# One late weight fill of an expert stream sent as eleven row-sliced transfers instead of one

## The chip, the cores and the metric

The kernel runs on one core of a Trainium2 chip. The metric is the device time of one execution in microseconds, and the lower one is the better.

## What is computed

One decoder layer on 256 tokens of width 1024: a mixer (attention beside a gated convolution), a cross-attention to a memory of 256 rows, then a mixture of experts, and a last RMSNorm. The change lies in the mixture of experts, which in the reference is this (cut):

```python
logits = (xt @ w_router + b_router).astype(jnp.float32)
top_v, top_e = lax.top_k(logits, TOP_K)          # 4 of 32 experts for each token
gate = jax.nn.softmax(top_v, axis=-1)
...
def expert_block(args):
    tok, e = args
    xb = xt[tok]
    gu = xb @ w_gate_up[e] + b_gate_up[e]        # 1024 x 2048
    g, u = gu[:, :D_FF], gu[:, D_FF:]
    g = jnp.minimum(g, SWIGLU_LIMIT)
    u = jnp.clip(u, -SWIGLU_LIMIT, SWIGLU_LIMIT)
    hmid = (u + 1.0) * (g * jax.nn.sigmoid(SWIGLU_ALPHA * g))
    return hmid @ w_down[e] + b_down[e]          # 1024 x 1024
```

All weights are float32. Each of the 32 experts has 8 MB of `w_gate_up` and 4 MB of `w_down`, and each is read once.

## The kernel before

The weights of the experts go through a ring of ten SBUF slots (`RING = 10`) of 2 MB each, 128 partitions by 4096 floats. A **fill** is one transfer of 2 MB into one slot: four fills of an expert carry `w_gate_up` (256 rows of the matrix each), two carry `w_down` (512 rows each), so there are 6 x 32 = 192 fills, numbered 0 to 191 by `fill_no`. Fill n goes to slot n modulo 10. In each fill every partition gets one contiguous run of 16 KB from memory; such a run of one partition is called a **row** here.

SyncE (SP) issues all fills, in the order of the list `STREAM`, in the loop of L478 to L516. Before it issues fill n it waits until TensorE has finished with fill n - 10 (`sp.wait_ge(freed, n - RING + 1)`, L509). L476 is the line of `fill`, which sends a whole fill as one DMA that increments the slot's semaphore `arrived[slot]` by 16. Only fill 191, the last, is sent in two halves (L513 and L514), the second on a semaphore of its own, `ld_last`.

TensorE waits for each fill with `pe.wait_ge(arrived[ring_slot(k, j)], ring_at(k, j))`, where `ring_at` says what the slot's semaphore has counted by then: 16 for each fill that the slot has held.

The last two experts, `A_EXP` = 30 and `B_EXP` = 31, are interleaved. Their fills come in this order: 180 to 183 the gate-up of A, 184 to 187 the gate-up of B, 188 and 189 the down of A, 190 and 191 the down of B. TensorE's program for them (L2187 to L2219) is: the gate-up of A and of B (`gate_up`, L2047), the down product of A on fill 188 (`down`, L2056), the transposes of B's hidden rows, the down product of A on fill 189, that of B on fill 190, the scatter of A's result to the tokens (`scatter`, L2076), the down product of B on the two halves of fill 191, and the scatter of B. Behind that come ScalarE and VectorE with the last norm (L964, L1533, L1534) and two stores of the result (L521).

After the fills SP issues one more load, the gain row of the last norm (L518), once `freed` has reached 186.

The transfers run on the core's 16 DMA engines. The name of a tile in the profile (R, A, QK, XM, XMT) is that of the SBUF tensor in which the slot lies.

Of the kernel before, what the change touches and what calls it, by code (L numbers as in the profile page):

```python
# [13 lines left out]
P = 128  # L14
# [19 lines left out]
RING = 10  # L34
FILLS = 6
GU_FILLS = 4
# [23 lines left out]
def trunk(nc, x, mem, positions, g_mix_norm, w_mix_in, cmp_pos_k, cmp_pos_v, cmp_w1_k, cmp_b1_k,  # L60
# [4 lines left out]
    with ctx:  # L65
# [3 lines left out]
        def sem(name):  # L69
            return ctx.enter_context(nc.semaphore(name))  # L70
# [175 lines left out]
        ring = [R_slot[0], R_slot[2], R_slot[1], R_slot[3], QK[:, :], XM[:, :], R_slot[4], A[:, 0:4096], R_slot[5], XMT[:, :]]  # L246
# [107 lines left out]
        arrived = [sem(f"arrived{i}") for i in range(RING)]  # L354
# [37 lines left out]
        A_EXP, B_EXP = E - 2, E - 1  # L392

        def fill_no(k, j):

            if k < A_EXP:
                return FILLS * k + j
            if j < GU_FILLS:
                return FILLS * A_EXP + (k - A_EXP) * GU_FILLS + j
            return FILLS * A_EXP + 2 * GU_FILLS + (k - A_EXP) * (FILLS - GU_FILLS) + j - GU_FILLS  # L400

        def ring_slot(k, j):
            return fill_no(k, j) % RING

        def ring_at(k, j):
            return 16 * (fill_no(k, j) // RING + 1)

        LAST_TWO = ([(A_EXP, j) for j in range(GU_FILLS)] + [(B_EXP, j) for j in range(GU_FILLS)]
                    + [(A_EXP, j) for j in range(GU_FILLS, FILLS)] + [(B_EXP, j) for j in range(GU_FILLS, FILLS)])
# [3 lines left out]
        def spare_slot(j):  # L413
            return 2 + j % SPARE

        with nc.Block() as block:
# [3 lines left out]
            def _(sp):  # L420
# [10 lines left out]
                for r, v in rows:  # L431
                    n = v.shape[0] // P
# [36 lines left out]
                def fill(e, j, slot):  # L469

                    if j < GU_FILLS:
                        src = w_gate_up[0, e, j * 2 * P:(j + 1) * 2 * P, :].rearrange("o (p c) n -> p (o c n)", c=2)
                    else:
                        f = (j - GU_FILLS) * 4 * P
                        src = w_down[0, e, f:f + 4 * P, :].rearrange("o (p c) n -> p (o c n)", c=4)
                    return sp.dma_start(ring[slot], src)  # L476

                for n, (k, j) in enumerate(STREAM):  # L478
                    if n == FILLS * A_EXP + 2:
                        sp.wait_ge(dve_flg, 1)  # L480
                        more = sp.value_load(flg[0:1, 1:2], min_val=0, max_val=1)
                        with sp.If(more > 0):
                            with sp.Fori(0, ROUNDS - 1) as r:
                                on = sp.value_load(flg[0:1, bass.ds(r + 1, 1)], min_val=0, max_val=1)
                                with sp.If(on > 0):
                                    with sp.Fori(0, E) as e:
                                        for i in range(FILLS):
                                            sp.wait_ge(g_freed, r * (E * FILLS) + e * FILLS + i + 1)
                                            fill(bass.ds(e, 1), i, spare_slot(i)).then_inc(g_arr[i % SPARE], 16)
                            sp.wait_ge(g_done, 1)  # L490
                    if n == 2:
                        sp.wait_ge(pe_two, TWO["q", 1])
                        for part in range(3):
                            sp.dma_start(b_raw[part * E:(part + 1) * E, 0:2 * FF], b_gate_up[0]).then_inc(ld_bias, 16)
                            sp.dma_start(b_raw[part * E:(part + 1) * E, 2 * FF:BW], b_down[0]).then_inc(ld_bias, 16)
                    if n == 4:
                        sp.wait_ge(pe_s2, T)
                    if n == 5:
                        sp.wait_ge(pe_two, TWO["oT", 1])
                    if n == 6:  # L500
                        sp.wait_ge(pe_xo, 3)
                    if n == 7:
                        sp.wait_ge(act_part, 3)
                    if n == 8:
                        sp.wait_ge(pe_xo, 4)
                    if n == 9:
                        sp.wait_ge(pe_lg, T)
                    if n >= RING:
                        sp.wait_ge(freed, n - RING + 1)  # L509
                    if n == FILLS * E - 1:  # L510
                        f = (j - GU_FILLS) * 4 * P
                        halves = w_down[0, k:k + 1, f:f + 4 * P, :].rearrange("o (p h c) n -> p h (o c n)", h=2, c=2)
                        sp.dma_start(ring[ring_slot(k, j)][:, 0:2 * D], halves[:, 0]).then_inc(arrived[ring_slot(k, j)], 16)  # L513
                        sp.dma_start(ring[ring_slot(k, j)][:, 2 * D:4 * D], halves[:, 1]).then_inc(ld_last, 16)  # L514
                    else:
                        fill(slice(k, k + 1), j, ring_slot(k, j)).then_inc(arrived[ring_slot(k, j)], 16)  # L516
                sp.wait_ge(freed, FILLS * A_EXP + GU_FILLS + 2)
# [67 lines left out]
            def _(act):  # L585
# [19 lines left out]
                def row_high(kc):  # L605
                    act.wait_ge(ld_row[ROW_GROUP[kc][0]], 16 * ROW_GROUP[kc][1])
                    if kc >= ROWB:
                        act.wait_ge(pe_rk, kc - ROWB + 1)
                    base, _, at = ROW_AT[kc]
                    for n, w in ((0, BANK), (1, BANK), (2, ROWC - 2 * BANK)):  # L610
                        nc.scalar.copy(row_hi[kc % ROWB][:, n * BANK:n * BANK + w], base[:, at + n * BANK:at + n * BANK + w]
                                       ).then_inc(act_rhi, 1)
# [926 lines left out]
            def _(pe):  # L1539
# [28 lines left out]
                def rows(kc):  # L1568
                    pe.wait_ge(dve_xlo, kc + 1)
                    _, part, at = ROW_AT[kc]  # L1570
                    for n, w in ((0, BANK), (1, BANK), (2, ROWC - 2 * BANK)):
                        pe.wait_ge(dve_rlo, 3 * kc + n + 1)
                        for t in range(T):
                            tok = slice(t * P, (t + 1) * P)
                            last = split_mm(bank(4 * t + n)[:, 0:w], x_hi[:, kc, tok], x_lo[:, kc, tok],
                                            row_hi[kc % ROWB][:, n * BANK:n * BANK + w], part[:, at + n * BANK:at + n * BANK + w], kc)
                    last.then_inc(pe_rk, 1)
                    return last
# [508 lines left out]
                def expert(k):  # L2087
# [7 lines left out]
                    for j in range(GU_FILLS):  # L2095
                        pe.wait_ge(arrived[ring_slot(k, j)], ring_at(k, j))
                        gate_up(j, xgT, ring[ring_slot(k, j)]).then_inc(freed, 1)
# [23 lines left out]
                    for i in range(FILLS - GU_FILLS):  # L2121
                        j = GU_FILLS + i
                        pe.wait_ge(arrived[ring_slot(k, j)], ring_at(k, j))
                        down(i, ring[ring_slot(k, j)]).then_inc(freed, 1)
# [41 lines left out]
                def gate_up_all(k):  # L2166
                    pe.wait_ge(m_bsel, k + 1)
                    pe.wait_ge(m_sTc, k)
                    bias(G_BANK, 0, bsel)
                    pe.wait_ge(m_xg, k + 1)  # L2170
                    bias(U_BANK, FF, bsel)
                    for j in range(GU_FILLS):
                        pe.wait_ge(arrived[ring_slot(k, j)], ring_at(k, j))
                        gate_up(j, xgT, ring[ring_slot(k, j)]).then_inc(freed, 1)
# [65 lines left out]
```

## Time and profile before

| | us |
|---|---|
| median of 3 runs | 1193.21 (1192.57 to 1193.85) |
| the profiled execution, whole time | 1193.11 |
| its span, first to last instruction | 1191.4 |
| TensorE (PE) busy | 1120.4 (94%) |
| VectorE (DVE) busy | 319.4 (27%) |
| ScalarE (ACT) busy | 233.5 (20%) |
| GpSimd (POOL) busy | 36.3 (3%) |
| DMA: 445.50 MB, mean | 374 GB/s |

The whole time is 1.7 us more than the span; what lies around the span is not seen by the profile. PE's busy time is that of pipelined matrix products, and the profile's model of their ends is rough. A wait is given with the one that released it last. The chain of waits goes back from the last instruction, at each step to what released it; the table of windows cuts the execution into stretches and gives for each the busy time of the engines, the granted clock and how much of the 16 DMA engines' time was in use (1.00 is all of them).

### The profile page before, as it was taken

The page shows a single profiled execution, that of the slowest core. Times are in us where ns is not written, and L with a number is a line of the kernel's source. Part 1 is how long each engine was busy: PE and PEld are TensorE (multiplying, and loading weights), DVE is VectorE, ACT ScalarE, POOL GpSimd, SP SyncE. Part 2 cuts the span into 40 slices and gives each one's busy share as a digit, 9 for nine tenths or more (in the row PEclk, how much of TensorE's full clock was granted, in tenths as well). Part 3 has the DMA queues.
Part 4 walks back from the last instruction along what each step waited for, and adds up shares of the span by engine and source line. Part 5 has one row for each costly group of instructions (what it writes and reads, how often), then busy time and mean ns, then how long its engine had stood idle before and what let it go on. Part 6 is the DMA issues. An engine that isn't in the chain of part 4 may idle for free.

```text
span 1191.4 us, 12868 instructions
## 1 busy us (share of the span) xinstructions
PE 1120.4 (94%) x5476; PEld 504.1 (42%) x5477; DVE 319.4 (27%) x717; ACT 233.5 (20%) x460; POOL 36.3 (3%) x35
## 2 busy tenths in 40 slices
PE   8999999999999999999999999999999989999897
PEld 7887668753333333333333333333333333333342
DVE  5787665233111111221111111111111111111111
ACT  6585555341000000100000000000000000000002
POOL 0000230220000000000000000000000000000000
PEclk9999999999999999999999999999999999999999
DMA  9915336778999999999999999999999999999995
GB/s 360 349 48 190 93 142 265 268 274 352 427 429 426 427 430 426 428 427 427 427 429 427 427 427 429 427 427 428 428 426 429 427 427 429 427 427 428 427 427 215
DMA packets 44298, 445.50 MB, mean 374 GB/s; under 512 B 6064, under 2 KB 10256, under 8 KB 19440
## 3 DMA queue, kind: packets, MB, share of 16 engines
q1 hardware_dynamic: 42496, 444.38, 89.5%
q8 instruction: 44, 0.72, 0.2%
q10 hardware_dynamic: 1744, 0.28, 0.1%
q14 instruction: 14, 0.11, 0.0%
HBM read 443.60 MB, written 1.05 MB: 373 GB/s over the span
## 4 chain that ended last, share of the span: by engine, by line
PE 59%; DMA 36%; DVE 2%; ACT 2%; issue 0%; SPq 0%; DVEq 0%; ACTq 0%
PE ps L2047 17%; DMA R<-in_w_gate_up 14%; PE ps L2056 13%; DMA XM<-in_w_gate_up 7%; DMA A<-in_w_gate_up 7%; PE ps L1544 4%; PE ps L2076 4%; DMA XMT<-in_w_gate_up 4%; DMA R<-in_w_down 3%; PE ps L1564 3%; PE ps L2023 3%; PE ps L1566 3%; PE ps L1565 3%; PE ps L1907 2%; PE ps L1800 1%; PE ps L2038 1%
## 5 line engine op out<-in xcount | busy, mean ns | idle before, releaser
L2047 PE MATMUL ps<-R,convT 128*64 128x512 f32 x1232 | 275.1, 594 | 20.0 <-DMA R<-in_w_gate_up 20.0
L1447 DVE TENSOR_SCALAR A<-ps 128x512 f32<-128x512 f32 x30 | 20.8, 692 | 648.9 <-PE ps L2047 648.9
L2047 PEld LDWEIGHTS ps<-R,convT 128*64 128x64 f32 x1232 | 88.0, 136 | 191.5 <-issue 142.6
L2056 PE MATMUL ps<-R,A 128*64 128x512 f32 x624 | 138.6, 592 | 1.3 <-DMA R<-in_w_down 1.3
L918 ACT ACTIVATE A<-A 128x512 f32<-128x512 f32 x30 | 18.9, 630 | 474.7 <-DVE A L1447 474.7
L2056 PEld LDWEIGHTS ps<-R,A 128*64 128x64 f32 x624 | 43.8, 136 | 79.7 <-issue 77.3
L2076 PE MATMUL ps<-A,convT 64*128 64x512 f32 x248 | 61.6, 615 | 0.7 <-ACT A L925 0.7
L925 ACT COPY A<-ps 128x512 f32<-128x512 f32 x30 | 17.6, 586 | 221.3 <-PE ps L2056 221.3
L2023 PE MATMUL ps<-H,convT 128*64 128x512 f32 x256 | 60.6, 592 | 0.0
L2047 PE MATMUL ps<-A,convT 128*64 128x512 f32 x208 | 47.0, 594 | 5.9 <-DMA A<-in_w_gate_up 5.9
L2047 PE MATMUL ps<-QK,convT 128*64 128x512 f32 x208 | 48.2, 606 | 3.2 <-DMA QK<-in_w_gate_up 3.2
L2047 PE MATMUL ps<-XM,convT 128*64 128x512 f32 x208 | 47.0, 594 | 3.7 <-DMA XM<-in_w_gate_up 3.7
L2038 PE MATMUL ps<-A,MK 96*64 96x512 bf16 x192 | 32.9, 393 | 15.4 <-ACT A L923 13.7
L2047 PE MATMUL ps<-XMT,convT 128*64 128x512 f32 x192 | 43.4, 594 | 3.7 <-DMA XMT<-in_w_gate_up 3.7
L1544 PEld LDWEIGHTS ps<-ident,A 128*128 128x128 f32 x272 | 35.3, 205 | 26.5 <-issue 22.5
L1544 PE MATMUL ps<-ident,A 128*128 128x128 f32 x272 | 41.6, 295 | 1.4 <-ACT A L914 0.7
L2076 PEld LDWEIGHTS ps<-A,convT 64*128 64x128 f32 x248 | 21.3, 186 | 40.5 <-issue 38.9
L1411 DVE TENSOR_TENSOR convT<-ps,prm 128x512 f32<-128x512 f32 x32 | 22.1, 692 | 46.8 <-PE ps L1544 46.8
L1566 PE MATMUL ps<-R_p,XM_p 128*128 128x512 f32 (+1 forms) x90 | 33.9, 376 | 0.0
L2023 PEld LDWEIGHTS ps<-H,convT 128*64 128x64 f32 x256 | 18.7, 137 | 35.7 <-issue 35.0
L923 ACT COPY A<-ps 128x512 f32<-128x512 f32 x30 | 17.6, 587 | 74.2 <-PE ps L1544 74.2
L1565 PE MATMUL ps<-R_p,XMT_p 128*128 128x512 f32 x80 | 31.1, 389 | 0.0
(323 smaller groups left out, 1244.6 us busy)
## 6 DMA issues: line engine op xcount, KB each, us to landing
R<-in_w_gate_up SPq DMA_DIRECT2D x77, 2048.0 KB, 40.8
R<-in_w_down SPq DMA_DIRECT2D x38, 2048.0 KB, 42.6
A<-in_w_gate_up SPq DMA_DIRECT2D x13, 2048.0 KB, 42.2
QK<-in_w_gate_up SPq DMA_DIRECT2D x13, 2048.0 KB, 41.4
XM<-in_w_gate_up SPq DMA_DIRECT2D x13, 2048.0 KB, 42.9
XMT<-in_w_gate_up SPq DMA_DIRECT2D x12, 2048.0 KB, 42.2
XMT<-in_w_down SPq DMA_DIRECT2D x7, 2048.0 KB, 44.6
QK<-in_w_down SPq DMA_DIRECT2D x6, 2048.0 KB, 38.0
```

The costliest lines, as they stand in the source:

```text
L1411: return V.tensor_tensor(dst, bank(U_BANK).rearrange("p (m n) -> p m n", m=KC), prm[:, R_XG:R_XG + KC].unsqueeze(2).to_broadcast([P, KC, S ...
L1447: V.tensor_scalar(gcl, bank(G_BANK), LIM, None, ALU.min).then_inc(m_gcl, 1)
L1544: return nc.tensor.transpose(dst, src, ident[0:k, 0:k])
L1564: mm(o, hi, whi, start=(kc == 0), stop=False)
L1565: mm(o, lo, whi, start=False, stop=False)
L1566: return mm(o, hi, wlo, start=False, stop=(kc == KC - 1))
L1907: last = mm(bank(4 * t + 2 + n), lhs(c), w(c, n), start=(c == 0), stop=(c == KC - 1))
L2023: last = mm(bank(X_BANK)[s * SLOTS:(s + 1) * SLOTS, :], sel[:, t, :], H[:, t, s * BANK:(s + 1) * BANK], start=(t == 0), stop=(t == 1), ski ...
L2038: last = mm(bank(b)[s * SLOTS:(s + 1) * SLOTS, :], which, b_prt[:, at + s * BANK:at + (s + 1) * BANK], start=True, stop=False, skip_group_ ...
L2047: last = mm(bank(b)[s * SLOTS:(s + 1) * SLOTS, :], xg[:, 4 * (j % 2) + 2 * c + j // 2, :], w[:, c * 2 * FF + at + s * BANK:c * 2 * FF + at ...
L2056: last = mm(bank(o)[s * SLOTS:(s + 1) * SLOTS, :], h[:, c, i * SLOTS:(i + 1) * SLOTS], w[:, c * D + s * BANK:c * D + (s + 1) * BANK], star ...
L2076: last = mm(bank(Y_BANK + 2 * t + s), selT[s * SLOTS:(s + 1) * SLOTS, t * P:(t + 1) * P], orow[s * SLOTS:(s + 1) * SLOTS, :], start=False, ...
```

## The change

Fill 186, the third gate-up fill of the last expert, is named `SHIFT` and is no longer one DMA of 128 rows. It becomes one DMA of its first 48 rows and ten DMAs of eight rows each, all issued by SP in a run, and each adds 16 to the slot's semaphore. `ring_at` adds the ten further increments for that fill. The bytes, their places in SBUF and all other instructions are the same. No later fill uses the slot.

```diff
+        SHIFT, EVEN_ROWS, ROWS_8 = FILLS * A_EXP + GU_FILLS + 2, 48, 8
+
         def ring_at(k, j):
-            return 16 * (fill_no(k, j) // RING + 1)
+            extra = (P - EVEN_ROWS) // ROWS_8 if fill_no(k, j) == SHIFT else 0
+            return 16 * (fill_no(k, j) // RING + 1 + extra)
...
+                    elif n == SHIFT:
+                        src = w_gate_up[0, k:k + 1, j * 2 * P:(j + 1) * 2 * P, :].rearrange("o (p c) n -> p (o c n)", c=2)
+                        sp.dma_start(ring[ring_slot(k, j)][0:EVEN_ROWS], src[0:EVEN_ROWS]).then_inc(arrived[ring_slot(k, j)], 16)
+                        for p in range(EVEN_ROWS, P, ROWS_8):
+                            sp.dma_start(ring[ring_slot(k, j)][p:p + ROWS_8], src[p:p + ROWS_8]).then_inc(arrived[ring_slot(k, j)], 16)
                     else:
                         fill(slice(k, k + 1), j, ring_slot(k, j)).then_inc(arrived[ring_slot(k, j)], 16)
```

SP's queue before, from fill 184 to the first half of fill 191 (the shape behind a name is partitions by floats):

```order
L476 DMA QK<-in_w_gate_up 128x4096
L476 DMA XM<-in_w_gate_up 128x4096
L476 DMA R<-in_w_gate_up 128x4096
L476 DMA A<-in_w_gate_up 128x4096
L476 DMA R<-in_w_down 128x4096
L476 DMA XMT<-in_w_down 128x4096
L476 DMA R<-in_w_down 128x4096
L513 DMA R<-in_w_down 128x2048
```

and the same stretch of SP's queue in the changed kernel (its L479 is L476 of before):

```order
L479 DMA QK<-in_w_gate_up 128x4096
L479 DMA XM<-in_w_gate_up 128x4096
L520 DMA R<-in_w_gate_up 48x4096
L522 DMA R<-in_w_gate_up 8x4096 x10
L479 DMA A<-in_w_gate_up 128x4096
L479 DMA R<-in_w_down 128x4096
L479 DMA XMT<-in_w_down 128x4096
L479 DMA R<-in_w_down 128x4096
L516 DMA R<-in_w_down 128x2048
```

The third DMA of the first list has become the third and fourth rows of the second, eleven DMAs in all. Nothing else has moved, on SP or on another engine.

## Rows read from the trace of the kernel before

**Rows 1.** Chain of waits, last part: start us, us, what.

```profile
1131.59 41.16 DMA R<-in_w_down
...
1172.88 3.65 PE ps L2056 x16
1176.54 1.92 PE ps L2076 x8
1178.46 3.61 PE ps L2056 x16
```

**Rows 2.** Waits of PE from 1113 us to the end: total us, times, longest.

```profile
PE ps L2056 <- DMA R<-in_w_down: 1.3, 1, 1.3
```

**Rows 3.** PE and PEld timeline: start us, us, engine line, tiles, count [idle before].

```profile
1163.16 0.26 PEld L2056 LDWEIGHTS ps<-R,A 128*64 128x64 f32 x4 [0.60 <-DMA R<-in_w_down]
...
1167.94 3.61 PE L2056 MATMUL ps<-XMT,A 128*64 128x512 f32 x16
```

**Rows 4.** DMA issues: fill 188, fill 190, first half and both halves of 191.

```profile
R<-in_w_down SPq DMA_DIRECT2D x1, 2048.0 KB, 41.6
...
R<-in_w_down SPq DMA_DIRECT2D x1, 2048.0 KB, 41.2
...
R<-in_w_down SPq DMA_DIRECT2D x1, 1024.0 KB, 40.0
...
R<-in_w_down SPq DMA_DIRECT2D x2, 1024.0 KB, 41.1
```

**Rows 5.** Windows: span, PE, PEld, DVE, ACT, POOL busy, PEclk, DMA share, GB/s.

```profile
800.00:1100.00 300.00, 273.51 (x1302) 94.71 (x1300) 48.46 (x110) 24.27 (x41) 0.00 (x0) 1.00 1.01 428
...
1170.00:1171.00 1.00, 1.00 (x8) 0.29 (x4) 0.00 (x0) 0.00 (x0) 0.00 (x0) 1.00 0.85 352
1171.00:1172.00 1.00, 0.56 (x4) 0.00 (x0) 0.00 (x0) 0.40 (x1) 0.00 (x0) 1.00 0.74 299
1172.00:1173.00 1.00, 0.12 (x2) 0.15 (x4) 0.00 (x0) 0.19 (x1) 0.00 (x0) 1.00 0.53 221
1173.00:1174.00 1.00, 1.00 (x6) 0.43 (x7) 0.00 (x0) 0.00 (x0) 0.00 (x0) 1.00 0.53 221
1174.00:1174.50 0.50, 0.50 (x4) 0.17 (x2) 0.00 (x0) 0.00 (x0) 0.00 (x0) 1.00 0.62 262
1174.50:1175.00 0.50, 0.50 (x4) 0.17 (x2) 0.00 (x0) 0.00 (x0) 0.00 (x0) 1.00 0.47 197
...
1176.00:1177.00 1.00, 1.00 (x6) 0.30 (x4) 0.00 (x0) 0.00 (x0) 0.00 (x0) 1.00 0.46 188
1177.00:1178.00 1.00, 1.00 (x8) 0.39 (x4) 0.00 (x0) 0.00 (x0) 0.00 (x0) 1.00 0.14 57
1178.00:1179.00 1.00, 1.00 (x8) 0.33 (x6) 0.00 (x0) 0.00 (x0) 0.00 (x0) 1.00 0.03 12
```

**Rows 6.** DMA queues of the page: packets, MB, share of 16 engines' span.

```profile
q8 instruction: 44, 0.72, 0.2%
```

**Rows 7.** SP timeline: two early eight-row transfers, then fills 186 to 188 and 191.

```profile
7.25 1.39 SPq L433 DMA_DIRECT2D prm_rows<-in_g_mix_norm  x1
...
9.39 0.34 SPq L433 DMA_DIRECT2D prm_rows<-in_g_mem_norm  x1
...
1107.28 0.33 SPq L476 DMA_DIRECT2D R<-in_w_gate_up  x1
1112.17 1.13 SPq L476 DMA_DIRECT2D A<-in_w_gate_up  x1
1121.49 0.33 SPq L476 DMA_DIRECT2D R<-in_w_down  x1
...
1135.19 0.33 SPq L513 DMA_DIRECT2D R<-in_w_down  x1
1135.57 1.00 SPq L514 DMA_DIRECT2D R<-in_w_down  x1
```

## Prediction

> **What bounds the kernel now.** I read the table of windows first. From 800 to 1100 us the 16 DMA engines are full, share 1.01 at 428 GB/s [rows 5]: in the expert stage the weights' way in sets the pace, not TensorE, though PE is busy 94% of the span. So the end is set by when the last fills land and what TensorE still has to do then. The chain of waits shows that place: the DMA of fill 190, issued at 1131.59 us, lands at 1131.59 + 41.16 = 1172.75; PE starts on it at 1172.88, and from there the down product, the scatter and the last down product follow without a gap [rows 1]. The list of PE's waits says how much of that is waiting: 1.3 us, once [rows 2]. The timeline agrees: PE's product before it begins at 1167.94 and takes 3.61, so it is done at 1171.55, 1.33 before 1172.88 [rows 1, 3]. From 1113 us on no other wait of PE for a load stands in that list. There is a smaller one in the weight loads: 0.60 us before fill 188's first one at 1163.16, where the regular gap in that row of loads is 0.28; fill 188 lands at 1121.49 + 41.6 = 1163.09 [rows 3, 4, 7]. So some 0.3 us are lost there too.
>
> Then I read how the stream ends. The share falls to 0.85 and 0.74 in the two stretches from 1170 to 1172, stands at 0.53 from 1172 to 1174, is 0.47 behind 1174.5 and 0.46 up to 1177, then 0.14 and 0.03 [rows 5]. With 16 engines: some seven run dry between 1170 and 1172, a straggler of theirs near 1174.5, and the other eight work on to 1177 and, the last of them, almost to 1179. Half of the engines end about 6 us ahead of the other half, though every transfer gives all the same rows. A fill has landed when its last engine is through, so the late half sets every landing of the tail. What makes it late is probably the fetching of instructions, the only other traffic in the stage: 44 packets, 0.2% of 16 engines' span [rows 6]. That is 0.002 x 16 x 1191.4 = 38 us of engine time, or 4.8 us each if eight engines carry it, the size of the lag; spread over all 16 it would make no half late.
>
> **The change, part by part.** One row is 16 KB; an engine moves 428 / 16 = 26.75 GB/s [rows 5], so a row takes 0.61 us. Fill 186 now gives each engine 8 rows. The 48 rows give each 3. If an eight-row transfer gives one row to each of eight engines, always the same, the ten give those eight 10 rows more: 13 on eight engines, 3 on the others, 5 rows up and 5 down, that is 3.06 us later on one half and 3.06 earlier on the other, in everything behind fill 186. The sum of the bytes and of the engine time is the same.
>
> The Trainium skill ("DMA: Bandwidth & Descriptors", the section on why a DMA increments its semaphore by 16) says that such a DMA takes the largest number of engines up to 16 that divides the rows on both sides, on this path the lowest-numbered ones. No row here names the engines.
>
> I take it that the eight are the early ones. The views don't show engines; followed packet by packet through the trace's record, the engine of the first instruction packet lacks the run of small packets that the early eight-row parameter loads leave on the engines they use. That is one packet, so a chance stays for the other way.
>
> *Landings.* The late half's last engine, near 1178.9, comes to 1175.8. The early straggler, near 1174.5, goes to 1177.5, and is now the last: the tail ends 1.4 us earlier, not 3.06. For fill 190 the same step gives 1172.75 - 1.4 = 1171.35. Bounds: 3.06 earlier, if the straggler gets no rows; 0.9, if it ends half a microsecond later than I read it in windows of that width.
>
> *PE.* It can start on fill 190 at 1171.55, or 0.3 earlier if the lost time at fill 188 goes too (that fill would land at 1161.7), unless VectorE's chain ahead of the transposes keeps it. With 0.13 from landing to start (1172.75 to 1172.88), the start is between 1171.48 and 1171.55: the gain is 1.33 to 1.40. However early the fill lands, more than 1.33 + 0.32 = 1.65 can't come out, because then PE is busy without a break. Bounds 0.9 and 1.65; I take 1.35.
>
> *Behind it.* All of the rest of the chain shifts along if fill 191 doesn't become the wait. Its first half lands at 1135.19 + 40.0 = 1175.19; the second, by the median of the two (41.1), at 1135.57 + 42.2 = 1177.8 [rows 4, 7]. Both come 1.4 earlier, to 1173.8 and 1176.4; PE wants them at 1178.46 - 1.35 = 1177.1 and half a product (1.8) later. Slack stays.
>
> *SP.* Ten more issues. An eight-row issue took 0.34 us in the quick case and 1.39 in the slow one [rows 7]: 3.4 to 13.9 us more behind 1107.28. The next fill was issued at 1112.17, held by `freed`, so 3.4 us is hidden and 13.9 puts fill 187 some 9 us late into the queue. That costs nothing as long as the engines have work: fills take 40 us from issue to landing [rows 4], of which their own bytes are 4.9. The cover is that queue of eight fills; without it, each late microsecond would be one of the end. Fill 186 itself may land with its straggler but is used only after the two fills ahead of it, and PE has no load wait there. The added wait value of `ring_at` costs no instruction.
>
> *Sum.* 1193.11 - 1.35 = 1191.76 for the profiled execution (its span, 1191.4, and 1.7 around it, unchanged). The median of the runs is 0.10 above it, so 1191.8 to 1191.9; I say **1191.8**.
>
> **The rivals.** *The eight-row transfers fall on the late half* (slower). Then fill 190 lands 3.06 us later, PE starts at 1175.94, and the second half of fill 191 at 1180.9 isn't late for PE, which gets there after 1181.5. All 3.06 go to the end: 1196.2. It decides with which half takes the rows, at any amount of shift. For it: no view names the half. Against it: the packet record, above.
>
> *Nothing shifts*, because a row of 16 KB is cut and an eight-row transfer is spread over all 16 after all. Then every engine keeps its bytes: 1193.2. Against it: the lists of SP's queue carry eight rows as the first dimension.
>
> *Each small transfer costs its engines a pause.* The halves of fill 191 land 1177.8 - 1175.2 = 2.6 us apart, and their bytes take 1.049 MB / 428 GB/s = 2.45, so up to 0.13 us might lie between two transfers, rounding included [rows 4, 5, 7]. Ten times that is 1.3 us on the early half, whose straggler would then bring fill 190 to 1172.7: the gain is gone, 1193.2. Against it: the share of the stage is full, though a transfer ends on each engine every 4.9 us.
>
> The Trainium skill goes further (same page, "Anatomy of one DMA" and "Rules for kernel authors"): about 2 us fixed for each DMA, so small ones should be put together. Paid one after the other, ten would be 20 us here and the time some 1212 us; the full share and the 2.6 us between the two halves speak against that reading, since the fixed part of one lies beside the bytes of another. I give it 0.01.
>
> **How the numbers follow.** 0.2% of 1193.2 is 2.4 us, about what a measurement of this kernel can tell from no change. The forecast has 0.80: 1191.8, between 1191.5 and 1192.3 by its bounds. A pause or no shift: 0.04 each, at 1193.2. The late half: 0.08, at 1196.2, and 0.01 for the fixed cost above. Something unseen that gives more than 2.4: 0.03, since PE's wait caps what I see at 1.65. So faster 0.03, same 0.88 (0.80, 0.04 and 0.04), slower 0.09. The runs of before spread 0.64 to either side of their median. The low end is 1193.21 - 1.65 - 0.64 = 1190.9, the high end the cases without a gain with part of that spread, 1193.5; outside lie the late half and little else.
>
> **What would show it.** In the changed profile: the share falls late and steeply, no long stretch near 0.5 before the end, the last bytes near 1177.5; PE's wait of 1.3 us for `in_w_down` gone or under 0.1; fill 190's landing near 1171.3; eleven issues on SP from 1107.3, and PE's chain from fill 190 on the same in length. I am wrong if the half-full stretch is longer (12 us rather than 6: the late half), as long as before (no shift), or if the wait is gone and the time still stands.

## The result and the profile after

The changed kernel is slower: 1209.07 us in the median of four runs (1208.12 to 1209.58) against 1193.53 of the kernel before (four runs, 1192.57 to 1193.95). The ratio is 1.0131, with an interval of 1.0115 to 1.0147. The profiled execution took 1209.58 us, with a span of 1207.8, which is 16.47 us more than that of before (1193.11). In the lines of TensorE's work, 8 is to be added in the changed kernel: `gate_up` is L2055, `down` L2064.

PE's waits for loads after 1113 us in the changed kernel (columns as in [rows 2]) answer to the one row there:

```profile
PE ps L2055 <- DMA R<-in_w_gate_up: 13.4, 1, 13.4
PE ps L2055 <- DMA XM<-in_w_gate_up: 2.6, 1, 2.6
PE ps L2064 <- DMA R<-in_w_down: 1.3, 1, 1.3
```

The wait that was to go, 1.3 us for fill 190, is still there. Two new ones have come ahead of it: 13.4 us for fill 186, the fill that was cut up, and 2.6 us for fill 185, which was not touched. PE's timeline (columns as in [rows 3]) gives their places, first in the kernel before, from fill 184 (QK) to fill 187 (A), where all four were there in time:

```profile
1148.30 4.84 PE L2047 MATMUL ps<-QK,convT 128*64 128x512 f32 x16
1152.96 3.61 PE L2047 MATMUL ps<-XM,convT 128*64 128x512 f32 x16
1156.40 3.61 PE L2047 MATMUL ps<-R,convT 128*64 128x512 f32 x16
1159.83 3.61 PE L2047 MATMUL ps<-A,convT 128*64 128x512 f32 x16
```

and then in the changed one:

```profile
1146.71 3.63 PE L2055 MATMUL ps<-QK,convT 128*64 128x512 f32 x16
1152.92 3.65 PE L2055 MATMUL ps<-XM,convT 128*64 128x512 f32 x16 [2.58 <-DMA XM<-in_w_gate_up]
1169.94 6.47 PE L2055 MATMUL ps<-R,convT 128*64 128x512 f32 x16 [13.37 <-DMA R<-in_w_gate_up]
1176.24 3.60 PE L2055 MATMUL ps<-A,convT 128*64 128x512 f32 x16
...
1189.35 3.65 PE L2064 MATMUL ps<-R,A 128*64 128x512 f32 x16 [1.30 <-DMA R<-in_w_down]
```

The product on fill 190 starts at 1189.35 instead of 1172.88 [rows 3], 16.47 later, which is the whole difference of the two executions. Its parts: 2.58 and 13.37 of waiting; 2.87 because the 16 products on fill 186 run slowly (the next product starts 6.30 after them, 3.43 in the kernel before); less 2.62, by which PE came to fill 185 sooner in this execution (1152.92 - 2.58 against 1152.96). That is 16.20; the other 0.27 lies in the small differences between. The 2.62 are not the change's doing. In this execution PE was 1.59 ahead at fill 184 already (1.72 at 1106.76, some 30 us before an engine came to fill 186), and the other 1.03 was lost in the execution of before: its products on fill 184 ran at a granted clock of 0.50 (1.2 GHz) from 1148 to 1150, behind two us in which PE was busy for 0.93, and took 4.66 to the next product, 3.63 here.

The chain of waits names no DMA behind the 13.4 us, nor behind the wait for fill 185, which is one DMA (columns as in [rows 1]); that it is fill 186 is read from the tile in the rows above:

```profile
1156.57 13.33 another core or an unknown queue
1169.94 9.90 PE ps L2055 x32
```

The windows say why fill 186 was late (changed kernel, columns as in [rows 5]):

```profile
1100.00:1138.00 38.00, 34.81 (x164) 13.89 (x162) 4.84 (x11) 2.39 (x4) 0.00 (x0) 1.00 1.01 427
1140.00:1160.00 20.00, 12.15 (x59) 4.83 (x55) 4.40 (x9) 1.80 (x3) 0.00 (x0) 1.00 1.00 206
1162.00:1168.00 6.00, 0.00 (x0) 0.00 (x0) 0.00 (x0) 0.00 (x0) 0.00 (x0) 0.50 1.01 254
1168.00:1174.00 6.00, 4.06 (x10) 1.22 (x12) 0.00 (x0) 0.00 (x0) 0.00 (x0) 0.50 0.97 407
```

Read the last two columns together. The share stays at 1.00, so no engine is without work; but the same 16 busy engines move 206 GB/s instead of 427. Followed packet by packet through the trace's record, a row that takes 0.61 us elsewhere takes about 1.2 from about 1139 us, when the first engines come to fill 186, to about 1168, when the last leave it; from 1140 to 1160 no row takes less than 1.0, so none of the 16 engines is spared. Some 29 us at half the rate lose about 15 us: 29 x (1 - 206 / 427) = 15.0. The column ahead of them is the granted clock: PE has nothing to do from 1156.6 on, the clock stands at 0.50 (1.2 GHz) from 1162, and the products on fill 186 run into that: 6.47 instead of 3.6.

On SP's queue the ten eight-row issues took 12.14 us, and the issues behind them also took longer than before, fill 188 (the last row here) 4.95 instead of 0.33 (columns as in [rows 7]):

```profile
1105.51 0.33 SPq L520 DMA_DIRECT2D R<-in_w_gate_up  x1
1105.88 12.14 SPq L522 DMA_DIRECT2D R<-in_w_gate_up  x10
1118.06 1.15 SPq L479 DMA_DIRECT2D A<-in_w_gate_up  x1
1119.77 4.95 SPq L479 DMA_DIRECT2D R<-in_w_down  x1
```

### The profile page after: what moved, and what is told of

It is laid out like the page before. It is cut to its first block, busy times and chain, and to the rows that moved or that the text cites. A ratio compares the mean times of both kernels' runs of the same rounds, so it can differ in the third digit from the quotient of the medians.

```text
span 1207.8 us, 12878 instructions
## 1 busy us (share of the span) xinstructions
PE 1122.0 (93%) x5476; PEld 503.1 (42%) x5477; DVE 319.2 (26%) x717; ACT 233.2 (19%) x460; POOL 36.3 (3%) x35
## 4 chain that ended last, share of the span: by engine, by line
PE 60%; DMA 32%; DVE 3%; ACT 2%; another core or an unknown queue 1%; issue 1%; SPq 0%; DVEq 0%; ACTq 0%
PE ps L2055 19%; DMA R<-in_w_gate_up 14%; PE ps L2064 13%; DMA A<-in_w_gate_up 7%; DMA XM<-in_w_gate_up 7%; PE ps L1552 4%; PE ps L2084 4%; DMA XMT<-in_w_gate_up 3%; PE ps L2031 3%; PE ps L1572 3%; PE ps L1574 3%; PE ps L1573 3%; PE ps L1915 2%; PE ps L1808 1%; PE ps L2046 1%
## 5 line engine op out<-in xcount | busy, mean ns | idle before, releaser
L2055 PE MATMUL ps<-R,convT 128*64 128x512 f32 x1232 | 278.3, 599 | 33.6 <-DMA R<-in_w_gate_up 33.5
L2055 PEld LDWEIGHTS ps<-R,convT 128*64 128x64 f32 x1232 | 88.4, 138 | 207.8 <-issue 145.0
L2064 PE MATMUL ps<-R,A 128*64 128x512 f32 x624 | 138.5, 592 | 1.3 <-DMA R<-in_w_down 1.3
L2064 PEld LDWEIGHTS ps<-R,A 128*64 128x64 f32 x624 | 43.8, 137 | 79.7 <-issue 77.3
L2055 PE MATMUL ps<-XM,convT 128*64 128x512 f32 x208 | 47.0, 594 | 6.3 <-DMA XM<-in_w_gate_up 6.3
L2055 PE MATMUL ps<-A,convT 128*64 128x512 f32 x208 | 47.0, 594 | 5.9 <-DMA A<-in_w_gate_up 5.9
L2055 PE MATMUL ps<-QK,convT 128*64 128x512 f32 x208 | 47.0, 593 | 2.7 <-DMA QK<-in_w_gate_up 2.7
L2055 PE MATMUL ps<-XMT,convT 128*64 128x512 f32 x192 | 43.4, 594 | 3.8 <-DMA XMT<-in_w_gate_up 3.7
```

The source lines that it names most:

```text
L2055: last = mm(bank(b)[s * SLOTS:(s + 1) * SLOTS, :], xg[:, 4 * (j % 2) + 2 * c + j // 2, :], w[:, c * 2 * FF + at + s * BANK:c * 2 * FF + at ...
L2064: last = mm(bank(o)[s * SLOTS:(s + 1) * SLOTS, :], h[:, c, i * SLOTS:(i + 1) * SLOTS], w[:, c * D + s * BANK:c * D + (s + 1) * BANK], star ...
```

## The experiments

Every kernel but one is the changed one with another cut of fill 186; each replaces L520 to L522 and the number of further increments in `ring_at`. In the code below, `slot` stands for `ring_slot(k, j)`, the `.then_inc(...)` of each transfer is left out, and names behind `#` are those of the runs. "Beside" a time stands that of the kernel before, taken along with it. Where no interval is given, a time is that of one run; single runs of one kernel differ by up to 4 us (1204.58 to 1208.21 in e1, 1192.20 to 1196.15 in the kernel before beside it), so less than that is not read from them. The names for theories: **Late half** (L): the rows landed on the engines that were late. **Sem** (S) or **Count**: what costs is the number of transfers and of their semaphore increments, or a transfer of fewer than 128 rows as such. **Read** (R) and **Write** (W, for neighbouring partitions): what costs lies on the side of the memory, or of SBUF. **Own**: in a 128-row fill each engine writes eight neighbouring partitions of its own, and a transfer is slow when engines write partitions of others. **One**: a transfer is slow when it gives an engine only one row. "Apart" means rows at a stride, "block" neighbouring rows.

### Which side, and whether eight engines matter

`e1_apart_both`: three transfers of 16 rows and ten of eight, at a stride over all 128 partitions.

```diff
+wide = [(e, 8, 16) for e in range(3)]
+half = [(e + 8 * h, 16, 8) for e in range(3, 8) for h in range(2)]
+for a, step, rows in wide + half:
+    sp.dma_start(ring[slot][a:P:step], src[a:P:step])
```

> Fill 186 with the same 3 + 10 rows for each of eight engines, but no transfer holds neighbouring rows: three transfers of 16 rows (every eighth row) and ten of eight rows (every sixteenth). Theory W, neighbouring partitions share one way into SBUF, and theory R, neighbouring runs of memory can't be read at once: the stretch at half the rate goes, and the shift alone is left, 1191.8 us (1.35 under before), PE's 1.3 us wait on fill 190 gone. Theory S, small transfers cost their engines something each, whatever rows they hold: as the change or a little worse, 1209 to 1212 us. Theory L, the eight-row transfers fall on the late half: 1196.2 us, with the half-full stretch at the end 12 us long.

Measured: 1205.88 us against 1192.96 beside it, ratio 1.0107 (1.0092 to 1.0122).

`e2_apart_in_sbuf` and `e3_apart_in_memory` are the same with one side in blocks (`src[at:at + rows]`, or `ring[slot][at:at + rows]`).

> As the kernel with rows apart on both sides, but each transfer reads one unbroken block of memory and writes partitions that lie apart (so the rows of fill 186 reach other partitions than they should, and the output is not the reference's). Theory W: 1191.8 us, no stretch at half the rate. Theory R: the stretch is back, 1205 to 1212 us. Theory S: 1209 to 1212 us.

> The other half: each transfer reads rows that lie apart in memory and writes a block of neighbouring partitions (again rows of fill 186 reach other partitions than they should). Theory W: the stretch at half the rate is there as in the change, 1205 to 1212 us. Theory R: 1191.8 us. Theory S: 1209 to 1212 us.

Measured: 1205.38 and 1210.06. No difference is seen by how the memory is read (e2 is as e1, e3 as the change); by how SBUF is written there is one, but spreading the partitions has not healed it.

`e4_48_and_80`: two transfers of 48 and 80 rows, three and five for each of 16 engines. (The trace records the increments that the DMA engines write to a semaphore when their share has landed, one for each engine; here called landings, they are 16 for each of the two.)

```diff
+for a, b in ((0, EVEN_ROWS), (EVEN_ROWS, P)):
+    sp.dma_start(ring[slot][a:b], src[a:b])
```

> Fill 186 as two transfers of neighbouring rows, 48 and 80, each over 16 engines, so no engine gets more rows than before. Theories W and R: each block has only 8 rows in every group of eight and so takes as long as a whole fill, 4.9 us instead of 1.8 and 3.1: fill 186 and all behind it 4.9 us later, about 1198 us. Theory S: one more transfer, under 0.5 us, 1193.5 us. Theory L: 1193.5 us.

Measured: 1203.98, and 209 GB/s from 1140 to 1160 at share 1.02. Most of the loss is there with two transfers and without any shift of rows. So neither the shift, to either half, nor ten small transfers is needed for it.

### How many rows

Three even cuts and one uneven: eight transfers of 16 rows apart, the same in blocks, two of 64 apart, and 120 + 8.

```diff
+for rows in [slice(c, P, 8) for c in range(8)]:            # f1_16_rows_apart
+for rows in [slice(16 * c, 16 * c + 16) for c in range(8)]: # f2_16_rows_block
+for rows in [slice(0, P, 2), slice(1, P, 2)]:              # f3_64_rows_apart
+for rows in [slice(0, 120), slice(120, P)]:                # f4_120_and_8
+    sp.dma_start(ring[slot][rows], src[rows])
```

> Fill 186 as eight transfers of 16 rows, every eighth row each, all 16 engines with 8 rows as before: no shift. Theory Own: a 128-row transfer deals rows 8e to 8e+7 to engine e, and the engines are at full rate only while each writes its own eight partitions; here engine e stays in them (row 8e+c of each transfer), so no half-rate stretch: 1193 to 1194 us. Theory Count: any transfer of fewer than 128 rows halves the rate of all engines while it is in work: 1204 to 1210 us. Theory Sem: one semaphore write behind every row empties the engine each time: 1204 to 1210 us.

> Fill 186 as eight transfers of 16 neighbouring rows: again 8 rows for every engine and one row for each semaphore write. Theory Own: engine e now writes partition 16c+e, which is its own only by chance: half rate, 1203 to 1210 us. Theory Count: 1204 to 1210 us. Theory Sem: as with the rows apart.

> Fill 186 as two transfers of 64 rows, the even ones and the odd ones: four rows of its own eight partitions for each engine in each. Theory Own: 1193 to 1194 us, no half-rate stretch (two transfers of 48 and 80 neighbouring rows gave 1204). Theory Count: 1203 to 1205 us, like 48 and 80. Theory Sem: like 48 and 80, 1203 to 1205 us, since there were 3 and 5 rows for a semaphore write and here 4.

> Fill 186 as 120 rows (over 15 engines, 8 rows each, each engine's own ones) and the last eight rows over eight engines. Theory Own: only eight rows are written by engines that they don't belong to: a short half-rate stretch, 1193 to 1197 us. Theory Count: 1203 to 1205 us. Theory Sem: 1193 to 1195 us.

Measured, with 1193.06 beside them: 1202.61, 1206.03, **1192.92** and 1203.29. The two transfers of 64 rows apart cost nothing: 428 GB/s in the stretch in which the change has 206 (windows of f3):

```profile
1140.00:1160.00 20.00, 18.16 (x90) 7.99 (x88) 4.40 (x9) 1.80 (x3) 0.00 (x0) 1.00 1.00 428
```

Two further results spoke against Own, the theory of the moment: 16 rows apart, one to each engine, were slow, and so were 120 rows.

How f1 is slow shows what the rate hangs on (its windows):

```profile
1140.00:1149.00 9.00, 7.16 (x38) 3.57 (x36) 4.40 (x9) 1.80 (x3) 0.00 (x0) 1.00 0.98 217
1149.00:1150.00 1.00, 1.00 (x8) 0.43 (x6) 0.00 (x0) 0.00 (x0) 0.00 (x0) 1.00 1.12 344
1150.00:1160.00 10.00, 4.61 (x22) 1.13 (x18) 0.00 (x0) 0.00 (x0) 0.00 (x0) 0.99 1.01 218
1162.00:1168.00 6.00, 6.00 (x18) 1.72 (x19) 0.00 (x0) 0.00 (x0) 0.00 (x0) 0.61 1.01 431
```

There are two slow stretches with a faster microsecond between them: the early engines' passage through fill 186, and the late ones'. Through each of them, the engines that carry whole 128-row fills are slowed as well: if only those in fill 186 were, the rate would be near three quarters of 428, not half, and in the record of packets no row takes less than 1.0 us from 1141 to 1148 or from 1151 to 1159.

### Transfers, or partitions

`g1_8_columns`: eight transfers of all 128 partitions, 512 columns each (`ring[slot][:, d]` from `src[:, d]`). `g2_32_rows_apart`: four of 32 rows, every fourth. `g5_blocks_from_memory` and `g6_blocks_into_sbuf`: two of 64 rows, with one side every second row and the other a block.

```diff
+for d, s in [(slice(c, P, 4),) * 2 for c in range(4)]:                               # g2
+for d, s in [(slice(0, P, 2), slice(0, 64)), (slice(1, P, 2), slice(64, P))]:        # g5
+for d, s in [(slice(0, 64), slice(0, P, 2)), (slice(64, P), slice(1, P, 2))]:        # g6
+    sp.dma_start(ring[slot][d], src[s])
```

> Fill 186 as eight transfers of all 128 rows, an eighth of the columns each: as many transfers as with 16 rows each, a semaphore write for every 16 KB of an engine as there, but all of an engine's eight partitions in each. Theory Own (full rate only while every engine works on the rows that a 128-row transfer gives it): 1193 to 1194 us, no half-rate stretch. Theory Sem (a semaphore write behind every 16 KB, or so many transfers, is what halves the rate): 1202 to 1204 us.

> Fill 186 as four transfers of 32 rows, every fourth row: two rows of its own for each engine and semaphore write, between 64 rows apart (1192.9) and 16 rows apart (1202.6). Theory Own: 1193 to 1194 us. Theory Sem: in between, some 5 us more than before.

> Two transfers of 64 rows that write the even and the odd partitions, as in the fast kernel with 64 rows apart, but read the first and the second half of the 2 MB as a block (rows reach other partitions than they should). Theory Write (what counts is which partitions an engine writes): 1193 to 1194 us. Theory Read (what counts is which memory it reads): 1202 to 1206 us, as with 48 and 80 neighbouring rows.

> The reverse: 64 rows that lie apart in memory, the even and the odd ones, written to the lower and the upper 64 partitions as a block (rows reach other partitions than they should). Theory Write: 1202 to 1206 us. Theory Read: 1193 to 1194 us.

Measured, with 1192.84 beside them: 1193.34, 1192.13, 1192.43 and **1202.57**. g5 and g6 differ in nothing but the side that is a block. Their windows, first g5, then g6:

```profile
1140.00:1160.00 20.00, 18.16 (x90) 7.59 (x88) 4.40 (x9) 1.80 (x3) 0.00 (x0) 1.00 1.01 428
```

```profile
1140.00:1160.00 20.00, 13.44 (x59) 5.27 (x55) 4.40 (x9) 1.81 (x3) 0.00 (x0) 0.90 1.00 219
```

So it is the partitions that a transfer writes, and not where it reads. Eight transfers and seven more increments in g1 cost 0.5 us, less than single runs differ by, so Sem falls; f3, g2 and g5 are below 128 rows and at full rate, so Count falls. g1 also answers for SP: its eight column transfers held the queue for 33.60 us, nearly three times as long as the changed kernel's, and cost no more than those 0.5 (SP's timeline of g1):

```profile
1106.52 33.60 SPq L521 DMA_DIRECT2D R<-in_w_gate_up  x8
1140.17 3.71 SPq L479 DMA_DIRECT2D A<-in_w_gate_up  x1
```

### The wait by itself, and eight rows in either half

`h1_fill190_halves` is the kernel before, not the changed one. Fill 190 comes in two halves of the columns, the second on a semaphore of its own, as fill 191 does, and PE waits for each half ahead of the eight products that use it. No row changes its engine.

```diff
-if n == FILLS * E - 1:
+if n >= FILLS * E - 2:
...
-down(0, down_ready(B_EXP, 0), U_BANK, hT_b).then_inc(freed, 1)
+w_half = down_ready(B_EXP, 0)
+down(0, w_half, U_BANK, hT_b, range(2))
+pe.wait_ge(ld_half, 16)
+down(0, w_half, U_BANK, hT_b, range(2, 4)).then_inc(freed, 1)
```

> The kernel before with fill 190 sent in two halves of the columns, all 128 rows in each, and TensorE's down product on it in two steps that wait for a half each, as fill 191 has it already. The first half lands 2.45 us earlier (1170.3), PE is ready at 1171.55 and reaches the second half, landing at 1172.75, at 1173.35: the wait of 1.33 us goes, 1191.9 us, all theories alike. If another wait takes its place, 1193.2.

Measured: **1191.04** us (11 runs) against 1192.73 (15 runs), ratio 0.9987 (0.9978 to 0.9996): faster than both kernels. In its PE timeline (`down` is L2057 there) the product on fill 190, the last row, starts right behind the one before it, with no wait in brackets:

```profile
1161.96 3.65 PE L2057 MATMUL ps<-R,A 128*64 128x512 f32 x16 [1.78 <-DMA R<-in_w_down]
...
1166.71 3.65 PE L2057 MATMUL ps<-XMT,A 128*64 128x512 f32 x16
1170.20 3.60 PE L2057 MATMUL ps<-R,A 128*64 128x512 f32 x16
```

The products on fill 188 and 190 in the kernel before:

```profile
1163.27 3.61 PE L2056 MATMUL ps<-R,A 128*64 128x512 f32 x16
...
1172.88 3.65 PE L2056 MATMUL ps<-R,A 128*64 128x512 f32 x16 [1.33 <-DMA R<-in_w_down]
```

From the one start to the other it is 8.24 us instead of 9.61, or 1.37 less: the wait for fill 190. PE's waiting for loads is not gone, though. In this execution PE was through with the gate-up sooner and waits 1.78 us for fill 188, to which it came without such a wait in the execution of before, slowed ahead of it at fill 184. The product on fill 188 starts 1.31 sooner than before, which the edit can't have done, since fill 188 goes ahead of fill 190. So of the 2.73 between the two profiled executions (1193.11 and 1190.38) about half is the edit's.

`h2_e8_low` and `h3_e8_high`: eight transfers of eight rows, each row eight partitions from the next, into the lower or the upper 64 partitions only.

```diff
+for rows in [slice(c, 64, 8) for c in range(8)]:       # h2
+for rows in [slice(64 + c, P, 8) for c in range(8)]:   # h3
```

> Fill 186 reduced to its lower 64 partitions (the upper half of the fill is left out, so the output is not the reference's), as eight transfers of eight rows, every eighth partition of the lower 64: if the eight engines are the first eight, each writes its own partitions. Theory Own: no half-rate stretch; half of the engines have 8 rows less, so 1191 to 1192.5 us. Theory One (one row of an engine in a transfer is slow wherever it goes, as 16 rows apart hinted): half rate while fill 186 is in work, 1198 to 1203 us.

> The same with the upper 64 partitions, the lower half of the fill left out: the same eight engines now write the partitions of the other eight. Theory Own: half rate, 1198 to 1203 us. Theory One: the same as in the lower partitions. If the transfers ran on the other eight engines, this one would be the fast one of the two.

Measured: 1200.08 and 1201.33, both slow with half of the bytes. Own, with eight neighbouring partitions for each engine, had one of them fast; in that form it falls here. `h4_e120` is 120 + 8 once more:

> 120 and 8 rows again, with one timed round, to see whether the half-rate stretch begins with the 120 rows (15 engines, 8 rows each) or with the eight: theory Own, if the 15 engines keep their own partitions, lets it begin only some 5 us after the first engine enters the fill; theory Count-of-engines (the partitions go with the number of engines a transfer is dealt over) lets it begin at once. Time as before, 1203.

Measured: 1203.32 (two runs), ratio 1.009 (1.0072 to 1.0109), as f4. The rate is down to 229 GB/s from 1140 to 1145 already: it falls with the 120 rows, and not some 5 us later, as Own would have it.

### What was open then

`i1_120_alone` sends the 120 rows and nothing behind them; `i2_64_32_16_16` mixes fast and slow cuts in one fill.

```diff
+for rows in [slice(0, 120)]:                                                    # i1
+for rows in [slice(0, P, 2), slice(1, P, 4), slice(3, P, 8), slice(7, P, 8)]:   # i2
```

> Fill 186 as its first 120 rows alone, one transfer; the last eight rows are left out, so the slot keeps old values there. Theory Own (an engine must write its own eight partitions): 120 rows in order are eight to each of fifteen engines, each its own, so nothing is slow, 1192 to 1193, and the time of 120 and 8 (1203) came from the eight rows. Theory Fifteen (a transfer that does not use all 16 engines, or not 8, 4 or 2 rows of each of them in place, is slow itself): about 1202 to 1203 and some 215 GB/s between 1140 and 1160.

> Fill 186 as 64 rows (every second), 32 (every fourth) and two of 16 (every eighth), all apart on both sides. If the slow rate is paid by the rows of the 16-row transfers alone (two of eight per engine, 0.6 us lost on each): 1194. If all engines are slow for as long as any one of them is in a 16-row transfer, the half-rate stretch is the lag between first and last engine (some 6 us) plus two rows, 9 to 12 us, half of it lost: 1197 to 1199. If a fill that holds such a transfer is slow as a whole: 1202.6, as eight of 16. If transfers of 16 rows are slow only among themselves: 1192.7.

Measured: i1 1202.88 (two runs; 1192.80 beside it), ratio 1.0085 (1.0056 to 1.0115). So 120 rows are slow by themselves: 221 GB/s from 1140 to 1160. They ran on fifteen engines (15 landings, where a whole fill has 16). One falls with that, since each engine has eight rows or none. i2: 1195.95 (eight runs), ratio 1.0028 (1.0016 to 1.0039); its windows:

```profile
1138.00:1143.50 5.50, 5.37 (x25) 1.67 (x21) 1.71 (x3) 0.73 (x2) 0.00 (x0) 1.00 1.01 429
1144.00:1149.00 5.00, 3.79 (x24) 2.35 (x26) 2.23 (x6) 0.58 (x1) 0.00 (x0) 1.00 1.02 301
1150.00:1151.00 1.00, 1.00 (x8) 0.38 (x6) 0.00 (x0) 0.00 (x0) 0.00 (x0) 1.00 0.97 410
1151.00:1155.00 4.00, 3.66 (x20) 1.21 (x18) 0.00 (x0) 0.00 (x0) 0.00 (x0) 1.00 1.01 295
1155.00:1162.00 7.00, 5.95 (x28) 1.90 (x30) 0.00 (x0) 0.00 (x0) 0.00 (x0) 1.00 1.01 431
```

The 64 and 32 rows pass at 429; there are two dips, where the early and the late engines pass the 16-row transfers. They lose 5 x (1 - 301/429) + 4 x (1 - 295/429) = 1.5 + 1.25 = 2.7 us, and the time is 3.15 longer. So the price is paid per row sent in a slow cut, by all engines together, and not by the fill as a whole. The measured time lies between two of the figures expected, since the two passages don't join into one.

## Why the prediction was wrong

**Right.** The end is set by the fills of the tail; PE's wait for fill 190 is on the path, and what was put on it (1.33 us, forecast gain 1.35) is about what h1 found by another edit: 1.69 by the medians, 0.48 to 2.62 by its interval, and 1.37 between the products on fill 188 and 190. SP's ten issues took 12.14 us, inside 3.4 to 13.9, and the DMA share stayed full behind them; in g1 the queue of fills covered 33.6.

**The step that failed** is in the change's parts: "The sum of the bytes and of the engine time is the same." The bytes are; the engine time isn't. The 0.61 us for a row was taken from whole fills [rows 5] and carried over to rows sent in other cuts. Measured, it is about 1.2, and for every engine, also for those that carry whole fills beside. That is 15 us where the gain at stake was 1.35, and it comes ahead of the tail: PE ran out of work at fills 185 and 186, where the prediction saw no load wait. "Fill 186 itself may land with its straggler but is used only after the two fills ahead of it" gave it a cushion, but one of PE's work on two fills (some 7 us), which 15 us exceed.

A row that would have warned was in the trace of before. Ahead of the expert stage eight loads of 64 neighbouring rows bring in `w_mix_out`. Its windows, whole loads first and then those:

```profile
100.00:108.00 8.00, 8.00 (x49) 5.93 (x50) 5.25 (x13) 3.62 (x13) 0.00 (x0) 1.00 1.02 417
...
114.00:122.00 8.00, 7.77 (x57) 6.45 (x56) 7.48 (x23) 4.67 (x15) 0.00 (x0) 1.00 1.02 213
```

Share 1.02 both times, 417 and 213 GB/s: the nearest row for a block of fewer than 128 partitions, and half the rate. The prediction has no row of it.

**A second step failed, behind the first:** "I take it that the eight are the early ones." The views don't name engines, but the landings say how many carry a transfer. The ten transfers have 80 of them (each adds 16 to the semaphore all the same), so each ran on eight engines. Fill 187 comes next, eight rows for every engine. It was through on two engines at 1154.6 and 1154.7, on the next twelve from 1163.8 to 1169.6, and on two more at 1173.2 and 1174.5. Eight early engines with 13 rows of fill 186 and eight late ones with three would have come through at about one time. Two early engines with three rows and two late ones with 13 make this picture, and in the packets, too, just two of the early engines can be followed through three rows only. So the shift did not even out the halves: the landings of fill 190 lie 13.81 us apart (1175.40 to 1189.21), 7.65 in the kernel before (1165.10 to 1172.75). By the prediction's own working, two late engines with five rows more would put fill 190 about 3 us later at the full rate as well. That is worked out and not measured, since the half rate lies over it.

One reading was wrong, too: the 44 packets of [rows 6] are those of the whole execution, and from 1080 us on there are four, with two of another queue. What makes half of the engines late was not tested and stays open.

**The rivals.** The late half taking the rows, at 1196.2, is not what made the loss: e4 moves no row between halves and loses 11 us. That nothing shifts falls in its price, 1193.2, and by the 80 landings. A pause for each transfer would have left the engines idle, and the share is 1.00; g1 has eight transfers at 1193.34. The fixed 2 us for each DMA came nearest, with 1212, but by accident: e4, with two transfers, would then cost some 2 us, and g1 some 14. (The section "Anatomy of one DMA" of the Trainium skill's page "DMA: Bandwidth & Descriptors", which the prediction cites for it, is on DMAs issued from GpSimd; these are issued from SP.) The wait for fill 190 was as long as before, 1.30.

**What halves the rate.** Shown is that it is decided on the side of SBUF, by the partitions that one transfer writes (g5 against g6). Fast are all 128, every second and every fourth; slow are blocks of 16, 64 and 120 rows and strides of eight, and mixtures with blocks of eight, 48 and 80 or with a stride of 16; the slowdown is shared by all engines, and it lasts as long as any engine is in a slow cut. Of the theories with which the runs were chosen, Write held, but not for neighbouring partitions alone (W); the others fell, Own in the form in which it was put. Fifteen, put for the 120 rows alone, came true in its figures and names no reason.

The Trainium skill has a rule for this ("SBUF — State Buffer", the section "Door 1: The DMA port swizzle"). It says that SBUF is reached through 16 ports, that bits 2 to 4 and bit 6 of a partition's number choose the port, and that a transfer's bandwidth goes by how many of the ports its partitions reach. By it, all 128, every second and every fourth partition reach 16 ports; the 80 from 48 on reach twelve; 64 in a block, 48 in a block and every eighth reach eight; 16 in a block, and eight at a stride of eight within 64 or at a stride of 16, reach four; eight in a block reach two. Fast and slow part by it, but for the 120 rows: 1192.1 to 1193.3 us for 16 ports (f3, g1, g2, g5), 1202.6 and more for a whole fill with fewer. Among the slow ones the times fall into its order too: 1202.6 for eight (f1, g6), 1204.0 for 48 and 80, 1205.4 to 1206.0 for mixtures of eight and four and for four (e1, e2, f2), 1209.1 and 1210.1 where most rows go out two ports at a time (the change, e3); but the steps between them are no larger than single runs differ by. Eight ports of 16 would make 214 of 428 GB/s, an estimate by this rule; f1 showed 217 and g6 219. The other amounts don't follow it. Four and two ports would make 107 and 53, and f2 and the change showed 207 and 206 from 1140 to 1160; twelve would make 321, and e4 showed 240 from 1158 to 1161, when its 80 rows alone were left of fill 186 (engines on whole fills are in these rates, too). That the other engines are slowed could follow from sharing the crowded ports. The rule was laid beside the runs only afterwards, and none was chosen to break it, so this is an explanation that fits in part and not one that was tested.

What it doesn't cover is the 120 rows (f4, h4, i1), which reach all 16 ports and were slow. They divide over fifteen engines rather than 16, which may spread an engine's rows over ports that others are writing. That points at a rival which no run tests: Own with a port of these in place of eight neighbouring partitions, so that a transfer is fast as long as each engine stays on the port that a whole fill gives it. It could fit all of the runs, by how the rows of a transfer are dealt out; which partitions an engine writes no view shows. So why the rate halves stays open.

The prediction weighed another page's rule and not this one, the one that spoke against the change: 80 of the 128 rows, two ports at a time.

## What to carry to other kernels

If a transfer of 128 rows into SBUF has to be cut, cut it by columns, or by every second or fourth partition, and not into blocks of rows: here the same bytes on the same busy engines took twice the time in blocks, and slowed the transfers beside them. In a profile read the rate beside the busy share, since a full share at half the rate looks like a full queue; and look up the nearest transfer of the same shape before carrying a price over from another. To rid TensorE of a wait for the last bytes of a fill, let it start on the first half of the columns, on a semaphore of its own (1.69 us by the medians here, 0.48 to 2.62), before moving anything between engines.

## What had not been expected of the hardware

- A transfer to a block of the partitions slows every engine, not its own alone: 206 GB/s at share 1.00 instead of 427, with about 1.2 us for a row of 16 KB instead of 0.61.
- Every second or every fourth partition is as good as all (428 GB/s each in f3 and g2); every eighth is not (217 in f1), and 120 of 128 are no better (221 in i1).
- The wait costs twice: behind 13.37 us without work PE's products on fill 186 ran at a granted clock of 0.50 and took 6.47 us instead of 3.6.
- Ten eight-row issues held SP's queue for 12.14 us, and eight column transfers of the same fill 33.60; the latter came out at 1193.34 beside 1192.84, no further off than single runs are.
- A transfer of eight rows ran on eight engines and one of 120 on fifteen, by the number of landings, and the eight were neither the early half nor the late one.
